# S5 parameters loaded first, and the S5 input factors made ahead of the first norm

**Trace summary.** One profiled execution on the slowest core, in us unless ns is written; L12 is line 12 of the kernel. 1 busy time (PEld: TensorE's weight loads), 2 busy tenths in 40 slices (PEclk: granted clock), 3 DMA queues, 4 the chain that ended last, 5 costly groups with the idle time before them and its releaser, 6 DMA issues.

```text
span 1441.7 us, 21888 instructions
## 1 busy us (share of the span) xinstructions
PE 1300.4 (90%) x9044; PEld 676.9 (47%) x9044; DVE 641.2 (44%) x1175; ACT 300.6 (21%) x508; POOL 60.2 (4%) x112
## 2 busy tenths in 40 slices
PE   4999888899999979889898999999999978988898
PEld 1445335764444424333345776874454433333344
DVE  5998862254333322222333678854433322232232
ACT  2226341321111111111112113131111111111111
POOL 0010581000000000000000000000000000000000
PEclk9999999999999999999998999989999999999999
DMA  9663874959999999999999872587999999999996
GB/s 380 226 212 87 162 221 183 394 233 376 417 421 421 426 427 427 429 423 430 426 418 341 316 275 117 217 351 298 372 425 422 422 428 426 425 430 428 428 420 271
DMA packets 54327, 502.78 MB, mean 349 GB/s; under 512 B 9740, under 2 KB 16652, under 8 KB 20236
## 3 DMA queue, kind: packets, MB, share of 16 engines
q1 hardware_dynamic: 53676, 499.18, 86.3%
q10 hardware_dynamic: 544, 2.10, 0.4%
HBM read 496.57 MB, written 4.69 MB: 348 GB/s over the span
## 4 chain that ended last, share of the span: by engine, by line
PE 61%; DMA 28%; DVE 7%; issue 2%; SPq 1%; ACT 1%; DVEq 0%; ACTq 0%
PE ps L753 56%; DMA arena<-in_w_experts 23%; DMA arena<-in_ada_w 4%; PE ps L1071 2%; PE ps L446 2%; SPq L490 1%; DVE arena L2052 1%; ACT arena L1419 1%; DVE arena L1879 0%; DMA arena<-in_mcst 0%; DVE arena L2245 0%; PE ps L806 0%; DVE arena L1874 0%; DVE arena L1875 0%; DVE arena L1892 0%
## 5 line engine op out<-in xcount | busy, mean ns | idle before, releaser
L753 PE MATMUL ps<-arena 128*32 128x512 f32 (+10 forms) x8224 | 1216.1, 485 | 122.2 <-issue 44.9
L753 PEld LDWEIGHTS ps<-arena 128*32 128x32 f32 (+5 forms) x8224 | 614.7, 130 | 708.4 <-issue 582.2
L1419 ACT ACTIVATE arena<-ps 128x512 f32<-128x512 f32 (+6 forms) x305 | 168.5, 552 | 923.3 <-PE ps L753 767.5
L1419 ACT ACTIVATE arena<-arena 128x256 f32<-128x256 f32 (+7 forms) x143 | 94.6, 683 | 152.6 <-DVE arena L2113 58.3
L2093 DVE SCALAR_TENSOR_TENSOR arena<-arena,ps 128x256 f32<-128x256 f32 x44 | 21.2, 481 | 228.4 <-ACT arena L1419 228.4
L2111 DVE CAST arena<-ps 128x512 bf16<-128x512 f32 x42 | 29.1, 692 | 165.5 <-PE ps L753 165.5
L2048 DVE COPY arena<-ps 128x512 f32<-128x512 f32 x44 | 30.4, 692 | 128.4 <-PE ps L753 128.4
L2081 DVE TENSOR_TENSOR arena<-arena 128x1024 bf16<-128x1024 f32 x42 | 51.5, 1226 | 37.3 <-ACT arena L1419 37.0
L1071 PE MATMUL ps<-arena 128*128 128x128 f32 x352 | 52.8, 273 | 0.0
L2113 DVE TENSOR_TENSOR arena<-ps,arena 128x1024 f32<-128x1024 f32 x42 | 51.4, 1225 | 1.4
L743 POOL MEMSET arena<- 128x1 f32 x2 | 0.2, 102 | 1186.2 <-PE ps L1071 1186.2
(11 more groups left out here) (234 smaller groups left out, 483.6 us busy)
## 6 DMA issues: line engine op xcount, KB each, us to landing
arena<-in_w_experts SPq DMA_DIRECT2D x70, 3072.0 KB, 20.6
arena<-in_w_experts SPq DMA_DIRECT2D x98, 1024.0 KB, 13.6
arena<-in_w_experts SPq DMA_DIRECT2D x38, 2048.0 KB, 19.7
arena<-in_ada_w SPq DMA_DIRECT2D x40, 1024.0 KB, 6.7
arena<-in_hy_w_in SPq DMA_DIRECT2D x6, 2048.0 KB, 13.7
arena<-in_ada_w SPq DMA_DIRECT2D x4, 2048.0 KB, 23.0
arena<-in_w_shared SPq DMA_DIRECT2D x2, 3072.0 KB, 10.1
arena<-in_hy_w_out SPq DMA_DIRECT2D x1, 4096.0 KB, 12.1
```

The source lines that it names most:

```text
L753: return pe.matmul(out, lhsT, rhs, start=start, stop=stop, skip_group_check=skip)
L1419: return act.activation(out, in_, func, **kw)
```

**Timings so far.**

| what | value |
| --- | --- |
| time, median of 3 runs | 1439.36 us |
| the profiled execution: its time, its span | 1443.63 us, 1441.7 us |
| busy in the span: TensorE, VectorE, ScalarE | 90%, 44%, 21% |
| 0 to 20 us: TensorE, VectorE, ScalarE busy, DMA share | 2.82, 6.65, 8.60 us, 0.90 |
| 20 to 40 us | 16.91, 14.79, 3.65 us, 1.01 |
| 40 to 60 us | 20.00, 18.77, 5.36 us, 0.53 |
| 60 to 80 us | 20.00, 19.31, 2.68 us, 0.60 |
| 80 to 100 us | 20.00, 19.55, 2.65 us, 0.59 |
| 100 to 120 us | 18.62, 19.38, 14.15 us, 0.72 |
| 120 to 140 us | 18.50, 17.46, 14.12 us, 0.30 |
| TensorE's longest waits for modulation weights, by the chain of waits | 7.16 us from 207.50 us, 10.00 us from 215.83 us |

**Computes.**

```python
mod = sc @ ada_w[li] + ada_b[li]
h = modulate(rmsnorm(x), sh1, sc1)
h_ctx = modulate(rmsnorm(ctx), mod_ctx[:D], mod_ctx[D:])
proj = h @ w_in            # latent queries, latent keys and values, S5 inputs
...
lam = complex(minimum(lam_re, -1e-4), lam_im)
lam_bar = exp(lam * exp(log_step))
b_bar = ((lam_bar - 1.0) / lam) * b_mat        # input factors
...
q = rmsnorm(proj[..., :Q_LORA], q_norm) @ w_uq # a latent's norm
```

**Modification.** The S5 parameters are issued ahead of `xT`. ScalarE makes the first S5 exponential before the square of `x`, and the square of `ctx` after the sines; two one-element activations (Exp before the parameters' wait, Sqrt before the norm's) are added. VectorE makes the factors ahead of the norm's reciprocal, and all 24 steps of the output tables ahead of the latents' norms.

```diff
             load(at(r_cst, NCST), A["cst"], "small_in")
+            load(at(rh, NS5P), A["s5p"], "s5p_in")
             load(xT, A["xT"], "x_in")
-            load(at(rh, NS5P), A["s5p"], "s5p_in")
             load(cx, A["ctxT"], "ctx_in")
...
+            f(at(r_pad + 2, 1), at(r_eps, 1), ACT.Exp)
+            act.wait_ge(sem("s5p_in"), 16)
+            ch.then(f(sm(0), s5("lst"), ACT.Exp), "s5_step")
             act.wait_ge(sem("x_in"), 16)
             ch.then(f(hT[:, :, L:2 * L], xT, ACT.Square), "squared")
-            act.wait_ge(sem("s5p_in"), 16)
-            ch.then(f(sm(0), s5("lst"), ACT.Exp), "s5_step")
-            act.wait_ge(sem("ctx_in"), 16)
-            ch.then(f(hT[:, :, 0:L], cx, ACT.Square), "squared")
             act.wait_ge(sem("args_ready"), 1)
             ch(f(sm(4), sm(1), ACT.Exp))
             ch(f(sm(5), sm(2), ACT.Sin))
             ch.then(f(sm(6), sm(3), ACT.Sin), "s5_step")
+            act.wait_ge(sem("ctx_in"), 16)
+            ch.then(f(hT[:, :, 0:L], cx, ACT.Square), "squared")
+            f(at(r_pad + 2, 1), at(r_eps, 1), ACT.Sqrt)
             act.wait_ge(sem("cleared"), 1)
             ch.then(rms(0, 512, 1, "norm_mm", out=rs0), "rms_ready")
...
             ch(dve.tensor_copy(B8[:, 1], pw[:, 1, 8]))
 
+            ch(tt(sm(15), sm(7), sm(7), M))
...
+            cmul((fb[:, 0], fb[:, 1]), (s5("br"), s5("bi")), (over(sm(20)), over(sm(21))), fb_tmp)
...
+                ch(dve.tensor_copy(bdi[rows, :, g2 * C5:(g2 + 1) * C5], fb[rows, 1]))
+
             dve.wait_ge(sem("rms_ready"), 1)
             ch(dve.reciprocal(rs0, rs0))
...
-            ch(tt(sm(15), sm(7), sm(7), M))
...
-                ch(dve.tensor_copy(bdi[rows, :, g2 * C5:(g2 + 1) * C5], fb[rows, 1]))
...
-            for i in range(16):
+            for i in range(CTAB_STEPS):
                 chunk_table(i)
 
             dve.wait_ge(sem("rms_ready"), 2)
...
             ch.then(stt(kvl, kvl, col("kvn"), stx, M, M), "lat_normed")
-            for i in range(16, CTAB_STEPS):
-                chunk_table(i)
             b_tables(2)
```

More of the change, by code:

```diff
@@ L1735, in _, with over @@
             ch(dve.tensor_copy(B8[:, 1], pw[:, 1, 8]))
+            ch(tt(sm(15), sm(7), sm(7), M))
+            ch(tt(sm(16), s5("lim"), s5("lim"), M))
+            ch(tt(sm(15), sm(15), sm(16), AD))
+            ch(dve.reciprocal(sm(16), sm(15)))
+            ch(ts(sm(17), pw[:, 0, 1], -1.0, None, AD))
+            ch(tt(sm(18), sm(7), sm(16), M))
+            ch(tt(sm(19), s5("lim"), sm(16), M))
+            ch(ts(sm(19), sm(19), -1.0, None, M))
+            cmul((sm(20), sm(21)), (sm(17), pw[:, 1, 1]), (sm(18), sm(19)), sm(22))
+            def over(v):
+                return v.rearrange("p (t c) -> p t c", c=1).broadcast_to([P, NT5, C5])
+            cmul((fb[:, 0], fb[:, 1]), (s5("br"), s5("bi")), (over(sm(20)), over(sm(21))), fb_tmp)
+            for g2 in range(2):
+                rows = slice(g2 * N5, (g2 + 1) * N5)
+                ch(dve.tensor_copy(bdr[rows, :, g2 * C5:(g2 + 1) * C5], fb[rows, 0]))
+                ch(dve.tensor_copy(bdi[rows, :, g2 * C5:(g2 + 1) * C5], fb[rows, 1]))
             dve.wait_ge(sem("rms_ready"), 1)
```

**After the run.** Change in run time: +0.3%.

The changed kernel takes 1443.2 us (median of 10 runs, 1440.01 to 1448.57), the kernel before, timed beside it, 1437.32 us (1435.67 to 1439.51). The ratio is 1.003 with a 95% interval of 1.0017 to 1.0044: the change costs 0.30%, that is 4.3 us (2.4 to 6.3). Forecast were 1441.5 us, 2.1 us more than before.

What follows compares the result with a forecast made beforehand. VectorE and TensorE trade the bound; 9.51 - 3.6 - 1.98 - 1.81 = 2.1 us later at the first projection, with nothing coming back, gives 1441.5 us, 0.15% slower, 8 times in 10 between 1439.0 and 1444.0 us.

Steps and rivals of the forecast that it cites:

- The sum at the first projection: At the first projection: 9.51 us of factor block less 3.6, 1.98 and 1.81 us, so 2.1 us later.
- a shift of the first projection stays to the end: From the first projection at 39.90 us TensorE is busy without a gap to 100 us, so 2.1 us are lost.
- two later waits of 7.2 and 10.0 us for modulation weights swallow the shift: Near 210 and 220 us, transfers not moving with TensorE swallow the shift: about 1439.4 us; no chance of its own given.
- nobody waits for the earlier tables: Behind the norms VectorE is some 7 us earlier with the tables; TensorE's gaps between 100 and 144 us end on ScalarE.
- the latents' norms still come ahead of the head projections: Before the head projections: the latents' norms come later, but still ahead of them; no size given.
- the last step, from delay to time: Whole kernel: the 2.1 us delay at the first projection is lost and nothing comes back, 1441.5 us, 0.15% slower.
- a different granted clock: In a later stage: the granted clock could differ by a few us either way; no chance of its own given.

Runs made afterwards that it cites:

- the kernel with neither delay: Changed kernel with the factor block's large half behind the context's modulation and the last 8 output steps behind the latents' norms; 1440.12 us, ratio 0.9998 to the kernel before.

**Why the prediction was right in direction and sum, and short in size.**

**Main cause.** The change makes the kernel slower because the factor block, 9.5 us of VectorE, stands ahead of the first norm, in a stretch where VectorE had only about 7.4 us of room, and so the first projection starts about 2.1 us late. The number that shows it: with this block alone moved, and nothing else changed, the first projection came 5.80 us late and the kernel took 6.6 us more than before (4.8 to 8.6); with the block done twice in the changed kernel it came 11.60 us late and the kernel took 14.1 us more (10.8 to 17.4). And without the delay the loss is gone: with the whole change the kernel took 1443.31 us, and with the large half of the block put behind the modulation, and 8 of 24 output steps behind the latents' norms so that nothing waits for those, it took 1440.12 us on the same chip, beside 1439.55 us for the kernel before (ratio 0.9998, 0.9985 to 1.0011). That last kernel differs from the whole change in two places, but in the trace of the whole change the later norms hold nobody up: they are done at 102.25 us, and the head projections start at 105.36 us without a wait for them.

**The sum at the first projection was right.** It was 9.51 us of work less 3.6 us won by the earlier parameters, less two waits of 1.98 and 1.81 us: 2.1 us late. Counted from the landing of the first large load, the first projection moved from 29.89 to 31.96 us, 2.07 us, in each of two traces of the change. The terms hold one by one: the powers of the step, behind ScalarE's exponential and sines, begin 3.70 us earlier (10.37 to 6.67 us behind that landing), and both of VectorE's waits are gone. With the block alone moved and the parameters loaded as before, the 3.6 us were missing and the projection was 5.80 us late; 5.72 follows from the same terms.

**That a shift of the first projection stays to the end was right.** The time grows with the delay: 6.6 us (4.8 to 8.6) for 5.80 us, 14.1 us (10.8 to 17.4) for 11.60 us, and for the 2.07 us of the change itself 4.3 us (2.4 to 6.3) in one set of runs and 3.3 us (1.4 to 5.3) in another.

**The rival, that two later waits of 7.2 and 10.0 us for modulation weights swallow the shift, was wrong**, though the one pair of profiles looked like it: 1.36 us apart at 40 us and level at 241.5 us. It rested on a misreading. These two times are those of transfers in the chain of what released what; TensorE itself stood still there for 1.14, 1.24 and 0.56 us, so there was little to swallow with. With the block alone moved the two transfers lasted 7.36 and 9.37 us instead of 7.16 and 10.00, and began 4 us later, each as TensorE ended the matmuls ahead of it: they move with TensorE. The pair misleads because executions differ by as much: among the traces of these kernels the first large load landed between 8.6 and 10.0 us, and the stretch from the head projections to the S5 outputs took 137.21 us before, 136.15 us with the change and 135.49 us in the kernel before with only its load order changed.

**That nobody waits for the earlier tables was right**: with the change VectorE's busy time between 120 and 140 us fell from 17.46 to 7.32 us, and TensorE's stayed the same (18.50 and 18.62 us).

**That the latents' norms still come ahead of the head projections was right, and narrow.** It holds only because the block was moved too, which lets VectorE start the tables earlier. With the new order of the output tables alone, TensorE waited 4.96 us for the query norm and the kernel lost 7.3 us (4.5 to 10.2).

**What was mis-sized** is the last step, from delay to time. I put one for one; the change cost 4.3 and 3.3 us for 2.07 us. The second interval holds 2.07, the first (2.4 to 6.3) just does not. The load order is not seen to be the remainder: alone it came to 0.9993 (0.9982 to 1.0005). With ScalarE's new order as well it came to 1.0015 (1.0001 to 1.0028), but the kernel with neither delay has both and came to 0.9998, and the two intervals overlap. The traces show one small piece: with ScalarE's new order TensorE has a wait of 0.43 us for ScalarE just ahead of the head projections that the kernel before does not have, and they come 0.30 us later behind the first projection's end. The other rival, a different granted clock, was not tested: its mean over the runs was 0.969 with the whole change, 0.972 with neither delay and 0.971 before, but part of that is the delay itself (with the block twice it was 0.50, the lower level of 1.2 GHz, from 40 to 51 us, while TensorE did nothing but wait). Whether a remainder of 1 to 2 us exists, and what it is, stays open.

**What was luck.** The forecast of 1441.5 us lies only 1.7 us below the measured 1443.2 us because the kernel before took 1437.32 us beside it and not the 1439.36 us that the forecast started from. A loss of over 0.2% was given 0.26 and one within 0.2% 0.66; 0.30% was measured (0.17% to 0.44%).

**What to carry to other kernels.**

Work moved into an engine's idle time is free only if the idle time is longer than the work, and gains time only if another engine waits for what it makes: add up the engine's waits up to the point where another engine depends on it, and split the block where they run out. Here the small part of the block fitted and the large one did not, and with the part that fitted the time was as before, since nobody waited for the tables. A part that is harmless in the whole can be costly alone, when another part bought its slack, so undoing one part of a change is a clean test only if the trace shows that nothing new waits. A transfer's length in a chain of releases is not the time that an engine stood still: read that from the idle time before the engine's own line. And a shift of 2 us in 1440 is not read from one pair of profiles: count from a common event, and let many runs decide.

**What the runs showed of the hardware that was not expected.**

A VectorE operation that takes two inputs from memory can stretch while GpSimd copies. In the changed kernel with the large half of the factor block put back behind the modulation, a table operation of 1,152 columns that takes 1.36 us elsewhere took 4.65 us beside GpSimd's copy, and the last multiplication of the changed kernel's latent norms took 2.11 us instead of 0.75 us; the reciprocal just ahead of it, with one input, ran beside the same copy in its usual 3.35 us. The Trainium skill, SBUF — State Buffer, section "Who interferes with whom", says that a VectorE instruction with two inputs from the on-chip memory contends with a GpSimd instruction that reads it, and that one with at most one such input, outside the two-port modes, does not; the trace agrees, with 4.65 and 2.11 us against 3.35 us unchanged. With the large half put back this cost 3.3 us just ahead of the norms, and TensorE waited 1.33 us for one of them.

In the middle of the S5 outputs TensorE stands still for about 2 us in every trace with no releaser in the profile (2.10 us before, 1.88 us after). No run here shows what it waits for.
